# RWKV fill in 16 whole slabs of 24 passes in place of 32 halves of 12

## What was changed

`rest` runs all 24 passes of a slab where it is called, and the calls for second halves are gone. A slab stands where its first half stood. The order of everything else, the engines' other programs and the transfers are as they were.

```diff
@@ -1953,15 +1953,14 @@
                         i = mm(pbank(7)[strip, :], scT[:, t, :], raw[:, r, kt, :], t < 4, t >= KD - 4)
                     i.then_inc(ada_used, 1)
 
-            def rest(j, i, half):
+            def rest(j, i):
 
                 n = stages["rest"][0] + i
-                if half == 0:
-                    pe.wait_ge(slab_lo, j * RS + (n + 1))
-                    if i % 4 == 0:
-                        pe.wait_ge(rest_out, j * RG + i // 4)
+                pe.wait_ge(slab_lo, j * RS + (n + 1))
+                if i % 4 == 0:
+                    pe.wait_ge(rest_out, j * RG + i // 4)
                 wh, wl = quads(whi[:, n % 2, :, :]), quads(wlo[:, n % 2, :, :])
-                for kt in (2 * half, 2 * half + 1):
+                for kt in range(4):
                     k = 4 * (i % 4) + kt
                     for q in range(2):
                         w = slice(q * P, (q + 1) * P)
@@ -1969,14 +1968,13 @@
                         mm(out, wh[:, kt, w], hhi[:, k, :], k == 0, False)
                         mm(out, wh[:, kt, w], hlo[:, k, :], False, False)
                         ins = mm(out, wl[:, kt, w], hhi[:, k, :], False, k == KD - 1)
-                if half:
-                    ins.then_inc(slab_used, 1)
+                ins.then_inc(slab_used, 1)
 
             def rwkv(j, dense):
 
-                def fill(i, half):
+                def fill(i):
                     if dense:
-                        rest(j, i, half)
+                        rest(j, i)
 
                 pe.wait_ge(gn_roots, j)
                 pe.wait_ge(pstate_rows, j)
@@ -1987,30 +1985,27 @@
                 mm(pbank(2)[:, 0:T], lora[:, 1, :], lsg[:, 0, :], True, False)
                 mm(pbank(2)[:, 0:T], lora[0:LORA_G - P, 2, :], lsg[0:LORA_G - P, 1, :], False, True).then_inc(lora_used, 1)
                 ada(j, 0)
-                fill(0, 0)
+                fill(0)
                 pe.wait_ge(kk_squares, j + 1)
                 mm(pbank(3)[:, 0:T], c("head"), v_sq[:, :]).then_inc(kk_sums, 1)
-                fill(0, 1)
 
                 pe.wait_ge(logdecay, j + 1)
                 pe.transpose(pbank(4)[:, 0:P], v_ld[:, 0:P], ident)
                 pe.transpose(pbank(4)[:, P:2 * P], v_ld[:, P:2 * P], ident)
                 pe.transpose(pbank(4)[0:m, 2 * P:3 * P], v_ld[:, TP:T], ident).then_inc(logdecay_turned, 1)
-                fill(1, 0)
+                fill(1)
                 pe.wait_ge(logdecay_rows, j + 1)
                 for b, cum, cum4 in ((0, "cumx", "lt4"), (1, "cumi", "le4")):
                     for ck in range(2):
                         mm(pbank(b)[:, ck * P:(ck + 1) * P], ldn[:, ck, :], c(cum))
                     i = mm(pbank(b)[:, TP:T], ldn[0:m, 2, :], c(cum4, m))
                 i.then_inc(cums_done, 1)
-                fill(1, 1)
                 ada(j, 1)
-                fill(2, 0)
+                fill(2)
                 pe.wait_ge(bonus_in, j + 1)
                 pe.wait_ge(kk_norms, j + 1)
                 mm(pbank(3)[:, 0:T], c("head"), v_sq[:, :]).then_inc(bonus_sums, 1)
-                fill(2, 1)
-                fill(3, 0)
+                fill(3)
 
                 pe.wait_ge(forms_decayed, j + 1)
                 pe.wait_ge(bonus_done, j + 1)
@@ -2046,12 +2041,11 @@
                 carry_wait()
                 pairs(2, r_).then_inc(pairs_done, 1)
                 small(0)
-                fill(3, 1)
                 pe.wait_ge(pairs_masked, 8 * j + 1)
                 carry_wait()
                 small(1)
                 ada(j, 2)
-                fill(4, 0)
+                fill(4)
 
                 for lev in range(LEVELS):
                     pe.wait_ge(et_done, j * LEVELS + lev + 1)
@@ -2066,16 +2060,13 @@
                             i = mm(pbank(4)[0:m, 32 * e:32 * e + 32], ETs[:, lev, e, :], Tns[:, e, :] if lev else ident[0:m, 0:m])
                     i.then_inc(x_done, 1)
                     if lev == 0:
-                        fill(4, 1)
                         continue
-                    if lev in (3, 4):
-                        fill(lev + 3, 1)
                     if lev == 2:
                         ada(j, 3)
                     if lev == 5:
                         ada(j, 4)
                     if lev in (1, 6):
-                        fill(5 if lev == 1 else 9, 0)
+                        fill(5 if lev == 1 else 9)
                     pe.wait_ge(x_in_sbuf, j * (LEVELS - 1) + lev)
                     pe.wait_ge(t_done, j * N_T + 2 * lev - 1)
                     if lev == 1:
@@ -2095,18 +2086,8 @@
                     i.then_inc(tx_done, 1)
                     if lev == 4:
                         ada_turn(2 * j + (ADA_1 + 1), 7)
-                    if lev == 1:
-                        fill(5, 1)
-                    elif lev == 2:
-                        fill(6, 0)
-                    elif lev == 5:
-                        fill(8, 1)
-                    elif lev == 6:
-                        fill(9, 1)
-                    elif lev == 3:
-                        fill(7, 0)
-                    elif lev == 4:
-                        fill(8, 0)
+                    if lev in (2, 3, 4):
+                        fill(lev + 4)
 
                 pe.wait_ge(state_in, j * (16 * NB) + 16 * NB)
                 pe.wait_ge(t_done, j * N_T + N_T)
@@ -2152,7 +2133,7 @@
 
                 right_sides(0)
                 ada(j, 5)
-                fill(10, 0)
+                fill(10)
                 pe.wait_ge(state_in_sbuf, j + 1)
                 carry_wait()
                 for e in range(2):
@@ -2163,11 +2144,10 @@
                     i = mm(mt, VN[0:m, 2, E[e]], As[:, e, 0, :], False, True, skip_group_check=True)
                 i.then_inc(srhs_done, 1)
                 solve(0)
-                fill(10, 1)
                 pe.wait_ge(srhs_in_sbuf, j + 1)
                 pe.transpose(pbank(1)[0:m, 0:P], MTs[:, :], ident).then_inc(srhs_turned, 1)
                 results(0)
-                fill(11, 0)
+                fill(11)
                 pe.wait_ge(srhs_rows, j + 1)
                 carry_wait()
                 for e in range(2):
@@ -2175,7 +2155,6 @@
                 i.then_inc(su_done, 1)
                 pe.wait_ge(mid_state, j + 1)
                 right_sides(1)
-                fill(11, 1)
                 pe.wait_ge(su_in_sbuf, j + 1)
                 carry_wait()
                 for e in range(2):
@@ -2187,7 +2166,7 @@
                     i = mm(y, Uss[:, E[e]], As[:, e, 3, :], False, True, skip_group_check=True)
                 solve(1)
                 ada(j, 6)
-                fill(12, 0)
+                fill(12)
 
                 pe.wait_ge(su_blocks, j + 1)
                 carry_wait()
@@ -2197,8 +2176,7 @@
                     i = mm(st, BN[0:m, 2, E[e]], Ublk[:, e, :, :].rearrange("p b v -> p (b v)"), False, True)
                 i.then_inc(sadd_done, 1)
                 results(1).then_inc(y_done, 1)
-                fill(12, 1)
-                fill(13, 0)
+                fill(13)
 
                 pe.wait_ge(end_state, j + 1)
                 carry_wait()
@@ -2209,18 +2187,15 @@
                     i = pe.transpose(pbank(1 + 2 * (b // 4))[0:64, (b % 4) * P:(b % 4 + 1) * P], endS[:, b, :], ident)
                     if b % 4 == 3:
                         i.then_inc(send_turned, 1)
-                fill(13, 1)
 
                 pe.wait_ge(y_copied, j + 1)
                 mm(pbank(0)[:, 0:T], c("head"), v_thw[:, :]).then_inc(gn_means, 1)
                 ada(j, 7)
-                fill(14, 0)
+                fill(14)
                 pe.wait_ge(gn_squares, j + 1)
                 mm(pbank(0)[:, 0:T], c("head"), v_sq[:, :]).then_inc(gn_vars, 1)
-                fill(14, 1)
                 ada_turn(2 * j + (ADA_1 + 2), 7)
-                fill(15, 0)
-                fill(15, 1)
+                fill(15)
 
             with pe.Fori(0, KA - 1) as j:
                 rwkv(j, True)
```

## What the kernel has to compute

```python
h = _rmsnorm(x, p['norm1_g']) * (1 + scale1) + shift1
z = h @ p['w_in']            # columns: RWKV part z_a, then q, k, v and two gates
z_a = z[..., :Z_A]
...
z_mix = z_a + (z_prev - z_a) * p['mu_shift']
...
def step(s, inp):
    r_t, w_t, k_t, v_t, kk_t, a_t = inp
    s_kk = jnp.einsum('bhvk,bhk->bhv', s, kk_t)
    s = (s * w_t[:, :, None, :] - s_kk[..., None] * (kk_t * a_t)[:, :, None, :]
         + v_t[..., None] * k_t[:, :, None, :])
    return s, jnp.einsum('bhvk,bhk->bhv', s, r_t)
s, ys = lax.scan(step, s0.astype(jnp.float32), xs)
```

## Where the time went without the edit

| | |
|---|---|
| median of 3 runs | 2756.23 us |
| the profiled execution | 2748.2 us |
| its span | 2746.1 us |
| granted clock, mean | 0.935 |
| PE busy | 2501.3 us (91%) |
| PEld busy | 2199.1 us (80%) |
| DVE busy | 1140.1 us (42%) |
| ACT busy | 970.0 us (35%) |
| POOL busy | 155.2 us (6%) |
| PE busy between 660 and 780 us | 112.42 of 120 us, granted clock 0.93 |

### One profiled run, no edit

The page is one execution under the profiler, slowest core; times in us unless marked ns, Lnnn a source line. Parts: engine busy times, 40 slices in busy tenths (PEclk is TensorE's granted clock), DMA queues, the critical chain, the costliest instruction groups (busy, mean ns, idle before and its releaser), DMA issues.

```text
span 2746.1 us, 49595 instructions
## 1 busy us (share of the span) xinstructions
PE 2501.3 (91%) x18698; PEld 2199.1 (80%) x18698; DVE 1140.1 (42%) x1785; ACT 970.0 (35%) x1387; POOL 155.2 (6%) x288
## 2 busy tenths in 40 slices
PE   5779989999999999999579889998999999999997
PEld 3169977878787877876356669988999999999996
DVE  2043353434434243341532335446555555444434
ACT  1033342332323233231254333334454554443332
POOL 0000010101011010101000000000000000000000
PEclk9989999989899999986778889999999999999998
DMA  6955444444545454453458864544555555555543
GB/s 174 323 183 167 131 159 143 139 161 150 162 135 175 139 169 143 148 161 131 143 170 317 294 224 152 161 139 124 167 164 164 167 162 167 163 166 167 164 153 95
DMA packets 327275, 460.97 MB, mean 168 GB/s; under 512 B 37617, under 2 KB 208771, under 8 KB 326659
## 3 DMA queue, kind: packets, MB, share of 16 engines
q1 hardware_dynamic: 319501, 450.49, 51.5%
q10 hardware_dynamic: 7634, 8.38, 0.9%
HBM read 442.93 MB, written 15.86 MB: 167 GB/s over the span
## 4 chain that ended last, share of the span: by engine, by line
PE 72%; issue 13%; DVE 5%; DMA 5%; ACT 2%; POOL 1%; SPq 1%; DVEq 0%; POOLq 0%; ACTq 0%
PE ps L1801 68%; DMA raw<-in_w_ada 3%; PE ps L2293 3%; DMA raw<-in_w_in 1%; DMA xnat<-in_x_sample 1%; DVE wlo L1323 0%; POOL dif L849 0%; POOL ET L859 0%; DVE srow L1661 0%; DVE smg L1653 0%; ACT kT L889 0%; DVE srow L1651 0%; DVE sq L1333 0%; PE ps L2312 0%; ACT whi L889 0%
## 5 line engine op out<-in xcount | busy, mean ns | idle before, releaser
L1801 PE MATMUL ps<-hhi,whi 128*128 128x288 f32 x2752 | 846.9, 308 | 24.2 <-DVE hlo L1367 21.5
L889 ACT ACTIVATE whi<-raw 128x1024 fp32r<-128x1024 f32 x496 | 524.8, 1059 | 941.4 <-PE ps L1801 830.3
L1801 PE MATMUL ps<-hhi,wlo 128*128 128x288 f32 x2752 | 822.8, 299 | 0.0
L1801 PE MATMUL ps<-hlo,whi 128*128 128x288 f32 x2752 | 822.2, 299 | 0.0
L1323 DVE TENSOR_TENSOR wlo<-raw,whi 128x1024 fp32r<-128x1024 f32 x384 | 469.9, 1225 | 648.9 <-ACT whi L889 648.8
L1801 PEld LDWEIGHTS ps<-hhi,whi 128*128 128x128 f32 x2752 | 528.1, 192 | 74.5 <-issue 60.3
L1801 PEld LDWEIGHTS ps<-hlo,whi 128*128 128x128 f32 x2752 | 528.7, 192 | 1.4
L1801 PEld LDWEIGHTS ps<-hhi,wlo 128*128 128x128 f32 x2752 | 527.8, 192 | 0.0
L1801 PE MATMUL ps<-fhi,wlo 128*128 128x288 f32 x704 | 207.7, 295 | 0.0
L1801 PE MATMUL ps<-fhi,whi 128*128 128x288 f32 x704 | 207.7, 295 | 0.0
L1801 PE MATMUL ps<-flo,whi 128*128 128x288 f32 x704 | 207.3, 294 | 0.0
(11 more groups left out here) (362 smaller groups left out, 3102.3 us busy)
## 6 DMA issues: line engine op xcount, KB each, us to landing
raw<-in_w_ada SPq DMA_DIRECT2D x192, 512.0 KB, 5.0
raw<-in_w_up SPq DMA_DIRECT2D x352, 256.0 KB, 2.9
raw<-in_w_in SPq DMA_DIRECT2D x160, 512.0 KB, 4.7
raw<-in_w_down SPq DMA_DIRECT2D x88, 512.0 KB, 3.7
kpage<-in_cache_k SPq DMA_DIRECT2D x64, 512.0 KB, 5.1
kpage<-in_cache_v SPq DMA_DIRECT2D x64, 512.0 KB, 4.8
raw<-in_w_out SPq DMA_DIRECT2D x32, 512.0 KB, 3.7
raw<-in_w_proj_a SPq DMA_DIRECT2D x16, 512.0 KB, 3.7
```

What stands on the lines that cost most here:

```text
L889: return act.activation(o, i, ACT.Copy, **k)
L1801: return pe.matmul(out, lhsT, rhs, start=start, stop=stop, **k)
```

## Expected

TensorE was taken to set the time in the seven iterations with the fill: 5.6 us more waiting less 1.3 for seams, about 4.3 us an iteration, 30 us over seven. It expected 2786 us, 2764 to 2812.

## Timing with the edit

New time over old: 1.0194, so slower.

The change made the kernel slower: 2809.97 us, median of four runs (2805.31 to 2812.64), against 2756.19 us for the kernel before beside them, a ratio of 1.0194 with a 95% interval of 1.017 to 1.0218. That is 53.8 us, inside the forecast range and near its upper end; the forecast of the likeliest case was 30 us. The profiled execution took 2812.64 us, with a span of 2810.7 us, granted clock 0.921.

A forecast was written before the change was run, and what follows sets the result against it.

The forecast's parts named there:

- the likeliest case: Whole kernel: about 4.3 us more an iteration, 30 us over seven, for 2786 us; slower given 83%.
- Step 1: Seven iterations with the fill: TensorE sets the time, busy 112.42 of 120.00 us; nothing behind the loop absorbs the loss.
- Step 2: Small products in the loop: waits that second halves had covered open, 5.6 us more waiting an iteration after 1.1 gained.
- Behind level 0: Between level 0 and level 1: the half there was fully used, so about 1.5 us of waiting appears.
- Xs at levels 3 and 4: Levels 3 and 4: without the half TensorE stands for the copy of Xs, about 0.85 us each.
- TT between levels and behind level 6: Between levels 1 and 2, 5 and 6, and behind 6: TensorE waits for VectorE's TT, about 2.1 us together.
- Us: Behind the first solve of the chunks: the copy of Us shows about 0.4 us of waiting.
- The modulation rows: At the iteration's end: TensorE waits for the copied ada rows, about 1.0 us.
- Level 6: At level 6: the 1.25 us wait mostly goes, as that place gets the double fill; 1.1 us gained.
- Step 3: Changes between fill and small products: 29 groups become 16, saving 13 seams of about 0.1 us, some 1.3 us an iteration.
- Step 4: Granted clock in the loop, 0.93: more idle time could lower it and take the time above 2810 us; not in the sum.

## Afterwards

### Why the direction and the range held and the size did not

In what follows, the levels are those of the triangular inverse. Each opens with a product X, which ScalarE copies (Xs); two products follow, from which VectorE subtracts Tn and then TT. TTs and ETs are the small counterparts of TT and of the matrix to be inverted, for the samples. Us is ScalarE's copy of the result of a solve behind the levels, and whi and wlo are the high and low part of a slab's weights.

**The main cause.** Second halves of slabs had stood behind the small products, where TensorE would otherwise wait for a copy or a subtraction. Run at the place of the first half instead, the same passes cover none of these waits. In the seven iterations TensorE's idle time rose from 53.5 to 81.7 us, and the same matmuls took 30.4 us longer (798.6 to 829.0 us busy), as the granted clock went from 0.92 to 0.89. With the second halves of nine slabs put back, 2, 4, 6, 7, 8, 9, 10, 11 and 14, and seven slabs left whole, the kernel took 2752.35 us against 2753.22 before the change, ratio 0.9989 (0.9969 to 1.0009). So all of the loss that can be measured is at those nine places. Six of the nine halves (2, 4, 6, 7, 9, 14) covered a wait that now stands open, that of slab 8 shortened the wait at level 6, and those of 10 and 11 covered hardly any: they cost clock.

**Step 1, what bounds the loop: right.** The forecast held that TensorE's order sets the time there, so that a wait comes out in full. The loop took 58.6 us more in the profiled executions, 28.2 of it idle TensorE and 30.4 busy, and the 1500 us behind the loop gave nothing back.

**Step 2, the waits: right in sum, wrong in parts.** The forecast had 5.6 us an iteration, 39 over the loop. Leaving out the wait at the start of each iteration, which shrank by 8.1 us over the loop for a reason that no run shows, the waits grew by about 36 us. That the sum came out is in part luck, as errors in its terms cancelled. Term by term and iteration:
- Behind level 0: 1.5 forecast. A wait of 1.64 us for TTs came, but one of about 1.1 us for ETs went; the forecast had left that one out of its sum.
- Xs at levels 3 and 4: 0.85 each forecast, 0.76 measured.
- TT between levels and behind level 6: 2.1 forecast for three places, 0.60 measured at one. Between levels, the next X needs Tn, which VectorE subtracts before TT, while TensorE is still in the second product. The forecast took the wrong one of two results.
- Us: 0.4 forecast, 0.2 measured. The modulation rows: 1.0 forecast, 1.2 measured.
- Level 6: 1.1 us of gain forecast from the double fill, none measured. ScalarE's copy of Xs stands there behind a weight copy that waits for a transfer, asked for only when the modulation products at level 5 are through. What counts is the fill between those products and that wait, and it stayed at 24 passes: half of slab 8 and half of slab 9 before, all of slab 9 after. With eight slabs in halves, 9 among them, and slab 8 whole, this wait grew to 2.9 us an iteration, and putting the half of slab 8 back too brought 16.5 us (from 2769.94 to 2752.35 us, each taken against the kernel before beside it).
- A wait not forecast: 10.5 us over the loop for `wlo` of slab 3, against 1.0 before. VectorE makes that part of slab 3 only behind a product of its own that takes the head sums from TensorE (774.69 us in the trace after, `wlo` at 775.07, the slab at 776.34). Half of slab 2 used to cover that chain; now the sums come behind all of slab 2 and slab 3 follows at once.

**Step 3, the seams: somewhat too large.** 1.3 us an iteration was forecast from 13 fewer changes between fill and small products at 0.1 us. Two halves took 2 times 1.67 us, a whole slab at full clock 3.27 (673.53 to 676.80 us in the trace after), 0.07 us saved a seam and 6 us over the loop. With seven slabs whole and the nine in halves, the time is that of before within 0.3%, so the saving isn't seen, and 3 us of it could not be.

**Step 4, the clock: the term that was left out.** The forecast named a lower clock only as a way to a time above 2810 us, and had no price for it in the sum. It is 30 us by the busy time of the two profiled loops. Taking the 28.2 us of idle time from the 53.8 between the medians leaves 26 us, an estimate with less of the executions' chance in it; either way it is about half of what came. So the range held in part by luck: a cost as large as the whole forecast of 30 us stood outside the sum, and the time ended 2 us below the upper bound. Where the clock's loss comes from is partly settled:
- With the six slabs in halves again that cover the waits forecast and the one for `wlo` (2, 4, 6, 7, 9, 14), the kernel took 2778.74 us, and in the loop busy time fell by 22.0 us and idle time by 11.1. So most of the clock's loss goes with the merging of these six slabs.
- Two thirds of the added time at half clock, 44 of about 64 us, are in the 30 us that follow the start of the first product with the state, behind level 6. TensorE was busy there for 30.00 us before and 29.8 after. In the iteration read, two waits end as this stretch begins, at 701.07 and 702.78 us, and the clock fell at 704; it fell twice more, at 714 behind a wait of 0.19 us and at 724 behind none. The windows view of this stretch (the clock is third from the end), kernel before and kernel after:

```profile
680.84:710.84 30.00, 30.00 (x244) 24.02 (x244) 8.57 (x13) 6.06 (x14) 0.00 (x0) 0.89 0.47 151
702.78:732.78 30.00, 29.81 (x233) 23.86 (x233) 6.96 (x9) 6.20 (x15) 0.00 (x0) 0.83 0.43 136
```

Summed over the seven iterations, the clock was at half there for 41 us before and 85 after, 64 with slabs 10 and 11 alone whole, and 40 with the nine in halves.

What else the runs show of it:
- With slabs 10 and 11 alone whole, between the products with the state, the kernel took 7.5 us more (ratio 1.0025, 1.0008 to 1.0042), and its profiled loop had 1.7 us more idle time and 9.2 more busy time than before. Two other pairs of kernels that differ in these halves alone, the change and this change with them put back, and six slabs in halves and the same six with them, were 6.6 and 8.8 us apart. So some 6 us or more, an estimate from 7.5 less 1.7, are clock without waiting.
- It isn't simply fill that was lacking there. With whole slabs and 12 passes repeated at each of the two places, the kernel was 29.7 us slower than the change by the medians and 20.9 by the profiled spans, about the 22 us of the passes or more. Why splitting helps and adding does not is open. So is how much of a lower clock is one execution's chance: the first 340 us, ahead of the loop and not touched by the change, were at 0.96 in the trace before and 0.94 in the one after, and the loop began 3.5 us later.

The Trainium skill, on its page "TensorE: Matmul & The Clock Gate", in the section "A second HAM failure mode: psum-queue depth-cycling", tells of another kernel in which frequent short pauses between groups of matmuls make the clock go back and forth between its two levels. The trace agrees as far as it goes: no wait of the changed loop, the one at the start of an iteration aside, is over 2.4 us, and the clock was at half for about 64 us more. That the pauses are the cause is not shown: with slabs 10 and 11 alone whole, 1.7 us more idle time came with 9.2 us more busy time.

### What to carry to other kernels

Where one engine's order interleaves long work with a chain of short steps, the number of pieces is worth little and their places much: a piece is worth the wait behind it, and cutting a seam here brought 0.07 us where a piece in the wrong place cost 0.8 to 2.4 an iteration. Read for each piece which result ends the wait behind it, through the in-order queues of the other engines down to the transfer, for a longer piece elsewhere may not move that result at all. And price the clock with the waits: here 28 us of idle time came with 26 to 30 us of slower matmuls.

### What was not expected of the hardware

The clock also fell directly behind stretches in which TensorE was busy throughout, with short products. The windows view of the trace after, in stretches of 4 us (length, busy time and matmuls of TensorE first, the granted clock third from the end):

```profile
700.00:704.00 4.00, 2.32 (x24) 2.08 (x24) 1.67 (x3) 2.06 (x4) 0.00 (x0) 1.00 0.30 100
704.00:708.00 4.00, 4.00 (x20) 2.50 (x20) 2.39 (x3) 0.59 (x2) 0.00 (x0) 0.57 0.26 50
708.00:712.00 4.00, 4.00 (x48) 3.78 (x47) 0.00 (x0) 0.00 (x0) 0.00 (x0) 1.00 1.05 381
712.00:716.00 4.00, 3.81 (x35) 3.36 (x34) 1.51 (x2) 1.76 (x5) 0.00 (x0) 0.81 0.30 97
716.00:720.00 4.00, 4.00 (x25) 3.67 (x24) 0.04 (x1) 0.27 (x1) 0.00 (x0) 0.76 0.00 0
720.00:724.00 4.00, 4.00 (x48) 3.68 (x49) 2.27 (x3) 1.82 (x4) 0.00 (x0) 1.00 0.00 0
724.00:728.00 4.00, 4.00 (x21) 2.56 (x21) 0.19 (x1) 0.28 (x1) 0.00 (x0) 0.59 0.44 107
```

What stood before two of the falls, in the timeline of PE:

```profile
709.91 1.09 PE L1801 MATMUL ps<-v_kk,s0T 64*64 64x4 f32 x16
...
721.01 1.09 PE L1801 MATMUL ps<-rkv,s0T 64*64 64x4 f32 x16
```

The fall at 704 follows two waits, of 1.50 and 0.60 us. The one at 714 follows products with the state, many of 4 columns each: TensorE was busy for 4.00 of 4.00 us and then stood for 0.19 us, for Us. The one at 724 follows such products and no wait at all, with 4.00 of 4.00 us busy twice. It isn't new with the change, only more frequent. In the kernel before the clock falls in the same place, with every stretch full:

```profile
680.00:684.00 4.00, 4.00 (x34) 2.86 (x34) 1.96 (x3) 1.71 (x3) 0.00 (x0) 1.00 0.00 0
684.00:688.00 4.00, 4.00 (x45) 3.70 (x45) 0.45 (x1) 0.35 (x2) 0.00 (x0) 0.87 0.93 285
688.00:692.00 4.00, 4.00 (x21) 3.56 (x22) 0.00 (x0) 0.64 (x3) 0.00 (x0) 0.50 0.71 243
```

The Trainium skill, on its page "TensorE: Matmul & The Clock Gate", in the section "Why this matters for your kernels", names idle gaps between bursts as what takes the clock down in mid-kernel. For the falls at 714 and 724 the measurement says otherwise, as the busy share beside them is full or nearly so.
